# Two modulation slabs per level of the recurrence's inverses, eight in the linear-attention stage

### Which function is being tuned?

```python
# recurrence of the RWKV mixer, both directions; the kernel solves it in chunks with triangular inverses
def step(s, inp):
    r_t, w_t, k_t, v_t, kk_t, b_t = inp
    sa = jnp.einsum('dbhvk,dbhk->dbhv', s, -kk_t)
    s = s * w_t[..., None, :] + sa[..., None] * b_t[..., None, :] + v_t[..., None] * k_t[..., None, :]
    return s, jnp.einsum('dbhvk,dbhk->dbhv', s, r_t)
...
# linear attention, both directions
o = gla_chunked(q, k, v, g_f) + flip(gla_chunked(flip(q), flip(k), flip(v), flip(g_b)))
...
# modulation vectors of the second block, for each of 2 layers: depends on c and c_ctx alone
ml = jnp.split(jax.nn.silu(c) @ w_ada[l] + b_ada[l], N_MOD, axis=-1)
mc = jnp.split(jax.nn.silu(c_ctx)[None] @ w_ada[l] + b_ada[l], N_MOD, axis=-1)
```

### What does the change do?

A constant for the levels replaces the literal 1 in the three engines' streams; the constants of the linear-attention stage become 4 and 4. All 72 slabs are still multiplied, in the same order. Before, 28 stood in the recurrence's four steps, 12 between the directions, 16 and 8 in the linear-attention stage, 8 behind the norms; after, 52, 12, 4 and 4, and none.

```diff
-ADA_PREP, ADA_MAT, ADA_GLA, ADA_GMAT = 12, 1, 16, 8
+ADA_PREP, ADA_MAT, ADA_LEVEL, ADA_GLA, ADA_GMAT = 12, 1, 2, 4, 4
...
                         if lv:
-                            ada(1)
+                            ada(ADA_LEVEL)
```

### What did one profiled run look like?

How to read it: one execution, slowest core, us unless ns; L and a number is a source line. 1 busy time by engine, 2 the same in 40 slices (tenths; PEclk the granted TensorE clock), 3 DMA queues, 4 the chain that set the end, 5 groups by cost and what they waited for, 6 DMA issues and landing times.

```text
span 3232.7 us, 54559 instructions
## 1 busy us (share of the span) xinstructions
PE 2980.5 (92%) x23333; PEld 2355.4 (73%) x23333; DVE 1466.3 (45%) x2114; ACT 978.6 (30%) x1442; POOL 366.3 (11%) x221
## 2 busy tenths in 40 slices
PE   6988777999999899899899989999899997999999
PEld 6876565677667599776566648888688886669899
DVE  6534243233233366582722234444544456571466
ACT  3211213222222244533621122222422224252343
POOL 5123000000000000131022100000000012215000
PEclk9999888999999999899999999999999998999999
DMA  6346858998989835321012212222222221204352
GB/s 240 137 165 254 338 218 348 415 370 341 391 344 375 361 144 182 118 78 53 1 53 102 81 65 92 95 100 92 75 95 91 98 97 65 91 15 182 143 185 90
DMA packets 77063, 547.73 MB, mean 169 GB/s; under 512 B 8385, under 2 KB 10433, under 8 KB 11057
## 3 DMA queue, kind: packets, MB, share of 16 engines
q1 hardware_dynamic: 76000, 540.05, 43.3%
q0 software_dynamic: 848, 4.52, 0.4%
HBM read 637.86 MB, written 1.05 MB: 198 GB/s over the span
## 4 chain that ended last, share of the span: by engine, by line
PE 81%; DVE 10%; ACT 4%; DMA 3%; issue 1%; POOL 0%; DVEq 0%; SPq 0%; POOLq 0%; ACTq 0%
PE bank L693 61%; PE bank L1037 8%; DMA ring<-slabs 3%; PE bank L1359 2%; DVE clow L2363 1%; ACT whi L1774 1%; ACT ht L1578 1%; PE bank L742 1%; DVE tiny L2516 1%; PE bank L872 1%; PE bank L1447 1%; PE bank L1428 1%; PE bank L859 1%; DVE wk L2493 1%; PE bank L709 1%
## 5 line engine op out<-in xcount | busy, mean ns | idle before, releaser
L693 PE MATMUL bank<-hhi,whi 128*128 128x256 f32 (+1 forms) x1408 | 482.5, 343 | 30.1 <-DVE hlo L1997 30.1
L693 PE MATMUL bank<-hlo,whi 128*128 128x256 f32 (+1 forms) x1408 | 476.9, 339 | 0.0
L693 PE MATMUL bank<-hhi,wlo 128*128 128x256 f32 (+1 forms) x1408 | 473.3, 336 | 0.0
L1977 DVE TENSOR_TENSOR wlo<-ring,whi 128x2048 fp32r<-128x2048 f32 x132 | 298.7, 2288 | 223.3 <-ACT whi L1547 196.2
L693 PE MATMUL bank<-fhl,whi 128*128 128x256 f32 (+1 forms) x1408 | 351.6, 341 | 0.0
L693 PEld LDWEIGHTS bank<-hhi,whi 128*128 128x128 f32 x1408 | 267.1, 190 | 70.2 <-issue 29.6
L1547 ACT ACTIVATE whi<-ring 128x2048 fp32r<-128x2048 f32 x132 | 251.2, 1908 | 218.3 <-PE bank L693 211.6
L693 PEld LDWEIGHTS bank<-hhi,wlo 128*128 128x128 f32 x1408 | 268.3, 191 | 30.2
L693 PEld LDWEIGHTS bank<-hlo,whi 128*128 128x128 f32 x1408 | 268.6, 191 | 26.3
L1037 PE MATMUL bank<-ring,wk 128*32 128x256 f32 x4064 | 256.2, 396 | 21.4 <-DMA ring<-slabs 13.1
L693 PEld LDWEIGHTS bank<-fhl,whi 128*128 128x128 f32 x1408 | 240.8, 188 | 35.4 <-issue 5.3
(11 more groups left out here) (440 smaller groups left out, 5147.3 us busy)
## 6 DMA issues: line engine op xcount, KB each, us to landing
ring<-slabs SPq DMA_DIRECT2D x542, 1024.0 KB
wk<-slabs SPq DMA_DIRECT2D x45, 1024.0 KB, 11.4
ac<-slabs SPq DMA_DIRECT2D x16, 1024.0 KB, 10.6
wk<-mixp POOLq DMA_DIRECT2D x1, 1040.0 KB, 12.6
xt<-xT SPq DMA_DIRECT2D x1, 1024.0 KB, 6.5
xt<-ctxT POOLq DMA_DIRECT2D x1, 1024.0 KB, 6.0
out<-xt SPq DMA_DIRECT2D x4, 256.0 KB, 2.4
cst<-maskc POOLq DMA_DIRECT2D x1, 960.0 KB, 14.4
```

The costliest lines, as they stand in the source:

```text
L693: last = pe.matmul(o, a, b, start=k == 0, stop=k == len(pairs) - 1)
L1977: tt_(wlo_of(n), slab(n), whi_of(rel).bitcast(F32), ALU.subtract).then_inc(sem("wlo"), 1)
```

### How fast was the old version?

| | before |
|---|---|
| time, median of 3 runs | 3228.16 us (3222.38 to 3233.09) |
| span of the profiled execution (no other time of it is given) | 3232.7 us |
| PE busy, whole span | 2980.5 us (92%) |
| DVE busy | 1466.3 us (45%) |
| recurrence, step 2 of 4, 185 to 218 us: PE busy, DMA share | 29.34 of 33.00 us, 0.52 |
| linear attention, 347 to 394 us: PE busy, DMA share | 34.93 of 47.00 us, 0.94 |
| slab products (L742) in 347 to 394 us | 27.84 us |

### What happened to the run time?

The edit cost 0.53% of the run time.

The changed kernel takes 3243.0 us (median of 8 runs, 3235.69 to 3253.8) against 3228.36 us for the kernel before (8 runs): a ratio of 1.0053, 95% interval 1.0038 to 1.0068, about 17 us more (the two medians alone lie 14.6 us apart, which is inside the interval). Run a second time on the chip beside the experiments it gave 3242.24 us and 1.0051 (1.0031 to 1.0071).

A forecast was written before the change was run, and what follows sets the result against it. Bound by TensorE in the recurrence and slab transfers in linear attention; +24 us for second slabs and -15.5 us from linear attention were summed to +8 us, 3236 us, 8 times in 10 between 3226 and 3248.

The forecast's parts named there:

- A second slab adds its full 1.00 us: Recurrence levels: each second slab adds 1.00 us to the chain of waits, 6 levels in 4 steps, 24 us.
- Transfers keep up: Recurrence levels: slabs land some 2.5 us apart; a level of 5.2 us takes two, with nine buffers in hand.
- Linear attention gains 19 us, of which the slower clock takes 3 to 4: Linear-attention stage: L975 comes 19 us earlier; half-rate products after PE idles some 12 us give back 3 to 4 us.
- The danger named, a slower clock in linear attention: Linear-attention stage: half rate lasting through four slabs and the output products; gain only 10 us, time 3243 us.
- The other way, that levels' slabs might lie hidden in waits: Recurrence levels: more slabs lie in waits than the chain shows, making the kernel faster; no size given.

### Why was the forecast right in sign and short by half?

The kernel became slower by about 17 us in 3228 (ratio 1.0053, interval 1.0038 to 1.0068). The forecast was +8 us, with a change within 0.3% as the likeliest outcome; the time fell inside its range.

**Main cause.** 24 modulation slabs were moved from a stage that idled on their transfers into the levels of the recurrence, in which TensorE has hardly any idle time. There their products cost 20.6 us, and with their transfers came 14 to 18 us more, against 19 us won in linear attention. TensorE's instructions arrive by DMA too, and late while slabs flow: its waits for them in the recurrence grew from 2.4 to 8.4 and 9.1 us in the two profiles of the changed kernel, and its other products ran 13.1 and 8.5 us slower at a lower mean clock. In the second profile the stages add up to 20.6 + 14.6 - 19.0 = +16 us, near the 15 to 17 us of the whole times. That the transfers bring on the waits is shown, and most of the slower running goes with them: with the products doubled in the kernel before and no slab more in flight, the recurrence grew by 20.9 us, hardly more than the products, and no wait for instructions appeared; with the change's transfers and 22 of the 24 added products left out it still grew by 17.5 us, and by 24.6 us when as many instructions were put back farther on, with 10.4 and 9.8 us of such waits.

**"A second slab adds its full 1.00 us": right in kind, too dear.** The levels' products follow the slabs with no pause for data, before and after, so all of it counts. Two slabs take 1.86 us, the second 0.86 us, 20.6 us for 24 where 24 us were put down.

**"Transfers keep up": right for the slabs, and the step that failed.** Over the whole recurrence TensorE waits 1.9 us for slabs, where it waited 3.0 us before. The sum took the transfers as free once the slabs were in time, and put their cost at nothing; it was 14 to 18 us (0.6 of them one more turn of a slab group in the levels). The trace before already showed one part of it: three waits put down to issue (time in which the engine waits for nothing that the profile shows), 0.25, 0.82 and 1.29 us, each ending 1.2 to 1.5 us after a packet of the instruction queue. They were 2.4 us in all and were read past. With the DMA share of the recurrence up from 0.53 to 0.70 they became 6.0 and 6.7 us more. The larger part is the clock: the mean granted clock of the recurrence fell from 0.93 to 0.88 and 0.91, and the products that stood there before took 13.1 and 8.5 us longer. With only the products doubled they took 2.9 us longer, with only the transfers 6.7 and 13.5 us; these are single profiles, and two of the same kernel lie 4.6 us apart. How the transfers slow the clock is shown in part. In the four profiles with more transfers, six stretches at the lower level begin in the levels within 3 us of the end of a wait for instructions; after one of them, in a kernel with the transfers alone, the clock stands at 0.50 from 303 to 320 us. Without the added transfers no stretch begins so. The other slow stretches lie beside pauses between the steps that every profile has; in the change there are more of them; why was not found, and it differs from one execution to the next.

**Linear attention gains 19 us, of which the slower clock takes 3 to 4: the gain right, the give-back too large.** The products L942 start 0.06 us after their operands instead of 9.4 us after them, and L975 3.5 us after its last operand instead of 13.6 us. The stage became 18.9 and 19.0 us shorter in the two profiles. After the 12.3 us pause the products L951 took 3.57 us instead of 2.60: about 1 us, not 3 to 4. The two errors of price, some 3.4 us each, would have brought the forecast to about +2 us; the instruction loads and the clock turned that into +16. That the measured time lies within the forecast's range owes something to luck: two prices too high stood against a cost left out.

**The danger named, a slower clock in linear attention, did not happen.** It was to bring 3243 us, and 3243.0 us were measured, but by chance: the four slabs and the output products L975 ran at a granted clock of 1.00 (411 to 421 us), and the stage gained 19 us and not 10. The other way, that levels' slabs might lie hidden in waits, did not happen either: the doubled products cost 0.87 us each.

What stays open: whole times put the cost of the transfers lower than the stage lengths do when the products are left out (about 8 us with the instruction stream kept at its length). Some 8 us of that kernel's experts, which no edit touched, are not explained.

### What carries over to other kernels?

Filler work is free only where its engine waits; a stage in which one engine goes through its products without a pause pays the filler's full price, however many semaphores it has. When bulk transfers are moved under a stretch of many short matmuls, look in the chain of waits for "issue" and in the transfers for the instruction queue: such a stretch consumes instructions fast (27 of the 172 packets of TensorE's instruction queue fell in the 216 us of the recurrence before the change, of 3233 us in all), and their loads share the DMA engines. Where an experiment takes instructions out, compare the lengths of the touched stages and not the whole times alone.

### What was not expected of the hardware?

- Instruction packets of 16.4 KB, each taking 0.9 to 1.0 us ahead of these waits, came so late while 1 MB slabs flowed that TensorE stood for up to 2.5 us, and it went on 1.2 to 1.6 us after the packet's end, in all 37 such waits of over 0.2 us in six traces.
- Two slabs multiplied back to back take 1.86 us, not twice 1.00.
- Leaving 22 x 8 products out of the recurrence brought the waits put down to issue in the experts, hundreds of us later, from 18.9 to 10.7 us in the profile; with as many instructions put back elsewhere they were 16.5 us.
